# PEER layer of an encoder kernel: expert gathers taken singly, each row's halves in the two column groups, and the residual moved to match

## The edit

Gelu, weight, diagonal and sum are done for each gather as soon as its own dot product is there, and its slot is free after its own sum. The two 512-wide halves of a row go into column groups 0 and 1 of TensorE and so to partitions 0 to 63 and 64 to 127 of PSUM; gathers of even and odd number go to two banks. The accumulated tile therefore stands otherwise than the residual tile X: X is moved by sixteen SBUF-to-SBUF DMAs of 128 KB (four for each tile), issued by SyncE after the weight loads 6 to 9. The norm's sum of squares is made of two half sums, added across partitions by a small matmul with a matrix `both` and kept in columns of their own, and the output leaves in two DMAs for each tile. The rest of the kernel is unchanged.

```diff
@@ -220,8 +220,10 @@
 
 
         twice = [at((O_REP01, O_REP23)[t // 2] + (t % 2) * 2 * D, 2, D) for t in range(NT)]
-        spare = at(O_JUNK, D)
-        h2 = [spare if t == 2 else twice[t][:, 1] for t in range(NT)]
+        h2 = [at(O_JUNK, D) if t == 2 else twice[t][:, 1] for t in range(NT)]
+        spare = at(O_X + 3 * D, 2, 512)
+        xs = [at(O_X + (t - 1) * D if t else O_JUNK, 2, 512) for t in range(NT)]
+        gain = at(O_BC + 3 * D, 512)
         ring = [at(o, 2 * D) for o in O_SLOTS]
         wq_half = [at(O_WQ + half * D, KD, P) for half in range(2)]
         wq_early = [[at(O_SLOTS[5 + h] + half * D, KD, P) if h else wq_half[half] for half in range(2)]
@@ -255,7 +257,10 @@
         wexp = small_buf(4 * TOPK).rearrange("p (a j c) -> p a j c", a=4, c=2)
         nmx, tsum, tinv = small_buf(4), small_buf(4), small_buf(4)
         dg, onehot = at(O_DIAG, 4, HALF), at(O_DIAG + 4 * HALF, 2, TOPK, TOPK)
-        fold = at(O_DIAG + 4 * HALF + 512, HALF)
+        both = at(O_DIAG + 4 * HALF + 512, 2, HALF)
+        fold = both[:, 0]
+        ssh, rstdh = small_buf(2 * NT).rearrange("p (t c) -> p t c", t=NT), small_buf(2 * NT).rearrange("p (t c) -> p t c", t=NT)
+        sdh = small_buf(2 * NT).rearrange("p (t c) -> p t c", t=NT)
 
 
         perm_in, c_in, cols_in, const_in, up_in = (sem("perm_in"), sem("c_in"), sem("cols_in"),
@@ -310,8 +315,9 @@
         home = homes(UNITS * GATHERS)
         dots_done, gelu_done, weight_done, diag_ready = (sem("dots_done"), sem("gelu_done"),
                                                          sem("weight_done"), sem("diag_ready"))
-        pairs_summed, sums_taken, fold_ready = sem("pairs_summed"), sem("sums_taken"), sem("fold_ready")
+        rows_summed, sums_taken, fold_ready = sem("rows_summed"), sem("sums_taken"), sem("fold_ready")
         rope_ready, tinv_done = sem("rope_ready"), sem("tinv_done")
+        squares_ready, squares_summed, moved = sem("squares_ready"), sem("squares_summed"), sem("moved")
         ssf_ready, out_ready, out_written = sem("ssf_ready"), sem("out_ready"), sem("out_written")
 
         def linker(eng, own):
@@ -421,6 +427,16 @@
             copy_rows(3)
             copy_upper(3)
 
+            def move_x(t):
+                if t:
+                    sp.wait_ge(moved, 64 * t)
+                else:
+                    sp.wait_ge(copied[2], 64)
+                for half in range(2):
+                    for c in range(2):
+                        sp.dma_start(xs[t][half * HALF:(half + 1) * HALF, c],
+                                     X[c * HALF:(c + 1) * HALF, t, half * 512:(half + 1) * 512]).then_inc(moved, 16)
+
             for i in range(2 * PH):
                 h, half = (i // 2 + EARLY) % PH, i % 2
                 if i < 2:
@@ -428,10 +444,14 @@
                 else:
                     sp.wait_ge(half_query, i - 1)
                 sp.dma_start(wq_half[half], wpq_d[h, half]).then_inc(wq_in[half], 16)
+                if 6 <= i < 6 + NT:
+                    move_x(i - 6)
             for t in range(NT):
                 sp.wait_ge(out_ready, t + 1)
-                sp.dma_start(out_d[t * P:(t + 1) * P, :], X[:, t]).then_inc(out_written, 16)
-            sp.wait_ge(out_written, 16 * NT)
+                for half in range(2):
+                    sp.dma_start(out_d[t * P:(t + 1) * P, half * 512:(half + 1) * 512].rearrange("(c q) d -> q c d", c=2),
+                                 xs[t][half * HALF:(half + 1) * HALF]).then_inc(out_written, 16)
+            sp.wait_ge(out_written, 32 * NT)
 
 
         @block.gpsimd
@@ -483,7 +503,7 @@
                     j, c = g_n // 2, g_n % 2
                     slot, before, _ = home[m]
                     if before is not None:
-                        pool.wait_ge(pairs_summed, before // 2 + 1)
+                        pool.wait_ge(rows_summed, before + 1)
                     elif slot in (6, 7):
                         pool.wait_ge(early_query, 2 * (slot - 4))
                     elif slot == 8:
@@ -638,8 +658,12 @@
 
             for u in range(8):
                 act.wait_ge(bc_done, u + 1)
-                tell(a.activation(bcast[:, u // 2, (u % 2) * 512:(u % 2 + 1) * 512], ps[:, 4 + u % 4],
-                                  ACT.Copy), bc_evac)
+                if u < 6:
+                    tell(a.activation(bcast[:, u // 2, (u % 2) * 512:(u % 2 + 1) * 512], ps[:, 4 + u % 4],
+                                      ACT.Copy), bc_evac)
+                else:
+                    rows = slice((u - 6) * HALF, (u - 5) * HALF)
+                    tell(a.activation(gain[rows], ps[rows, 4 + u % 4], ACT.Copy), bc_evac)
 
 
             def copy_mixT(t):
@@ -695,38 +719,37 @@
                 tell(a.activation(etop[:, n % 4], tops[:, n % 4], ACT.Exp, bias=nmx[:, n % 4:n % 4 + 1],
                                   accum_out=tsum[:, n % 4:n % 4 + 1]), topk_exp)
 
-            def pair(n, j):
-
-                p = n * PAIRS + j
-                act.wait_ge(dots_done, 2 * p + 2)
-                tell(a.activation(agelu[:, n % 4, j], adot[:, n % 4, j], ACT.Gelu), gelu_done)
-                if j == 0:
+            def weigh(n, g):
+
+                m, j, c = n * GATHERS + g, g // 2, g % 2
+                act.wait_ge(dots_done, m + 1)
+                tell(a.activation(agelu[:, n % 4, j, c:c + 1], adot[:, n % 4, j, c:c + 1], ACT.Gelu), gelu_done)
+                if g == 0:
                     act.wait_ge(gates_ready, n + 1)
-                act.wait_ge(gelu_done, p + 1)
-                for c in range(2):
-                    tell(a.activation(wexp[:, n % 4, j, c:c + 1], agelu[:, n % 4, j, c:c + 1], ACT.Copy,
-                                      scale=gates[:, n % 4, j, c:c + 1]), weight_done)
-                if p == 0:
+                act.wait_ge(gelu_done, m + 1)
+                tell(a.activation(wexp[:, n % 4, j, c:c + 1], agelu[:, n % 4, j, c:c + 1], ACT.Copy,
+                                  scale=gates[:, n % 4, j, c:c + 1]), weight_done)
+                if m == 0:
                     act.wait_ge(fold_ready, 1)
-                if p >= 2:
-                    act.wait_ge(pairs_summed, p - 1)
-                for c in range(2):
-                    act.wait_ge(weight_done, 2 * p + c + 1)
-                    tell(a.activation(dg[:, 2 * (p % 2) + c], fold, ACT.Copy,
-                                      scale=wexp[:, n % 4, j, c:c + 1]), diag_ready)
+                if m >= 4:
+                    act.wait_ge(rows_summed, m - 3)
+                act.wait_ge(weight_done, m + 1)
+                tell(a.activation(dg[:, m % 4], fold, ACT.Copy, scale=wexp[:, n % 4, j, c:c + 1]), diag_ready)
 
             def square_sums(t):
 
-                act.wait_ge(pairs_summed, (t + 1) * PH * PAIRS)
+                act.wait_ge(rows_summed, (t + 1) * PH * GATHERS)
                 if t == 0:
-                    act.wait_ge(copied[2], 64)
+                    act.wait_ge(moved, 64 * NT)
                 else:
                     act.wait_ge(out_ready, t)
-                b0 = 2 * (t % 2)
-                link(a.activation(spare.rearrange("p (a b) -> p a b", a=2), ps[:, b0:b0 + 2], ACT.Square,
-                                  accum_out=ss[:, t:t + 1]))
-                link(a.activation(sd[:, t:t + 1], ss[:, t:t + 1], ACT.Sqrt, scale=1.0 / D, bias=eps),
-                     ssf_ready)
+                for c in range(2):
+                    tell(a.activation(spare[:, c], ps[:, 2 * (t % 2) + c], ACT.Square, accum_out=ssh[:, t, c:c + 1]),
+                         squares_ready)
+
+            def root_sums(t):
+                act.wait_ge(squares_summed, t + 1)
+                tell(a.activation(sdh[:, t], ps[:, 4, 0:2], ACT.Sqrt, scale=1.0 / D, bias=eps), ssf_ready)
 
             square_y(0)
             copy_mixT(2)
@@ -743,29 +766,34 @@
             copy_h2T(1)
             square_x(2)
             exp_top(1)
-            pair(0, 0)
+            weigh(0, 0)
+            weigh(0, 1)
             square_y(3)
-            pair(0, 1)
+            weigh(0, 2)
+            weigh(0, 3)
             copy_h2T(2)
             square_x(3)
-            for j in range(2, PAIRS):
-                pair(0, j)
-                if j == 4:
+            for g in range(4, GATHERS):
+                weigh(0, g)
+                if g == 9:
                     copy_h2T(3)
             for n in range(1, UNITS):
-                for j in range(PAIRS):
-                    pair(n, j)
-                    if j == 0 and n <= PH:
+                for g in range(GATHERS):
+                    weigh(n, g)
+                    if g == 1 and n <= PH:
                         if n == 1:
                             copy_query(0)
                         copy_query(2 * n - 1)
-                    if j == 1 and n + 1 < UNITS:
+                    if g == 3 and n + 1 < UNITS:
                         exp_top(n + 1)
-                    if j == 5 and n < PH:
+                    if g == 11 and n < PH:
```

(80 more changed lines are left out.)

## What the kernel has to compute

```python
def peer(h, w_peer_q, sub_keys_1, sub_keys_2, expert_u, expert_v):
    ...
    def one_block(xb):                      # 128 tokens
        qry = (xb @ w_peer_q).reshape(P, PEER_HEADS, PEER_DKEY)        # 8 heads, 2 x 128
        s1 = jnp.einsum('phd,nd->phn', qry[..., :half], sub_keys_1)
        s2 = jnp.einsum('phd,nd->phn', qry[..., half:], sub_keys_2)
        v1, i1 = lax.top_k(s1, PEER_TOPK)                              # 16
        v2, i2 = lax.top_k(s2, PEER_TOPK)
        ...
        top_s, pos = lax.top_k(cand_s, PEER_TOPK)
        eidx = jnp.take_along_axis(cand_i, pos, axis=-1)
        gates = jax.nn.softmax(top_s, axis=-1)
        u = expert_u[eidx]
        a = jnp.einsum('phkd,pd->phk', u, xb)
        w = gates * jax.nn.gelu(a, approximate=False)
        return jnp.einsum('phk,phkd->pd', w, expert_v[eidx])

# in reference(), after the token mixer:
h = rmsnorm(x, g_pre_ffn[l]) * (1.0 + sc2) + sh2
y = peer(h, w_peer_q[l], sub_keys_1[l], sub_keys_2[l], expert_u[l], expert_v[l])
x = x + gt2 * rmsnorm(y, g_post_ffn[l])
```

## Where the time went without the edit

| | |
|---|---|
| median of 3 runs | 1670.44 us (1669.96 to 1670.49) |
| profiled execution | 1669.32 us, its span 1667.5 us |
| TensorE matmul busy | 1153.3 us (69%) |
| VectorE busy | 1147.5 us (69%) |
| ScalarE busy | 554.7 us (33%) |
| GpSimd busy | 661.3 us (40%) |
| gathers (L495) | 512 issues, 545.29 MB on their queue, 78.0% of 16 engines' span |
| one gelu, weight, diagonal | 203, 287, 340 ns mean (L702, L707, L715) |
| first part of the chain of waits | DMA 41%, PE 29%, DVE 16%, ACT 7% |

### One profiled run, no edit

How to read it: one execution, slowest core, us unless ns; L and a number is a source line. 1 busy time by engine, 2 the same in 40 slices (tenths; PEclk the granted TensorE clock), 3 DMA queues, 4 the chain that set the end, 5 groups by cost and what they waited for, 6 DMA issues and landing times.

```text
span 1667.5 us, 14692 instructions
## 1 busy us (share of the span) xinstructions
PE 1153.3 (69%) x4344; PEld 439.5 (26%) x4344; DVE 1147.5 (69%) x2628; ACT 554.7 (33%) x1682; POOL 661.3 (40%) x578
## 2 busy tenths in 40 slices
PE   6999999976888777656555555555665655565564
PEld 3666356532222222211111111111111111111111
DVE  6897563565766666677777777777777777767754
ACT  4425422241432323333233323332322332323322
POOL 1532300023445344345444454445444434445441
PEclk9999999989999989977777877778677678778777
DMA  8961012389899999999999999999999999999994
GB/s 350 362 218 47 1 51 101 82 315 387 352 426 426 426 426 426 427 427 427 427 427 427 427 427 427 425 426 427 425 420 427 423 426 426 426 426 424 428 419 196
DMA packets 86560, 599.70 MB, mean 360 GB/s; under 512 B 9840, under 2 KB 10096, under 8 KB 17488
## 3 DMA queue, kind: packets, MB, share of 16 engines
q0 software_dynamic: 74880, 545.29, 78.0%
q1 hardware_dynamic: 11600, 53.47, 8.7%
HBM read 593.22 MB, written 2.10 MB: 357 GB/s over the span
## 4 chain that ended last, share of the span: by engine, by line
DMA 41%; PE 29%; DVE 16%; ACT 7%; issue 4%; POOL 3%; DVEq 0%; POOLq 0%; SPq 0%; ACTq 0%
DMA arena<-in_uv,arena 40%; PE ps L1124 15%; DVE arena L1488 6%; POOL arena L495 3%; PE ps L1078 3%; DVE arena L1183 3%; ACT arena L715 3%; PE ps L792 2%; PE ps L1036 2%; ACT arena L707 2%; PE ps L897 1%; ACT arena L702 1%; PE ps L1093 1%; PE ps L905 1%; PE ps L896 1%
## 5 line engine op out<-in xcount | busy, mean ns | idle before, releaser
L1124 PE MATMUL ps<-arena 128*64 128x512 f32 x2048 | 681.4, 802 | 474.3 <-ACT arena L715 474.1
L495 POOL DMA_INDIRECT arena<-in_uv,arena x512 | 594.4, 1161 | 856.8 <-PE ps L1124 618.6
L1488 DVE CUSTOM_DVE_ANT_0 arena<-arena 128x1024 f32<-128x1024 f32 x512 | 625.8, 1226 | 236.8 <-DMA arena<-in_uv,arena 229.6
L1124 PEld LDWEIGHTS ps<-arena 128*64 128x64 f32 x2048 | 153.6, 168 | 899.2 <-ACT arena L715 675.4
L702 ACT ACTIVATE arena<-arena 128x2 f32<-128x2 f32 x256 | 52.1, 203 | 865.0 <-DVE arena L1488 864.8
L715 ACT ACTIVATE arena<-arena 128x64 f32<-128x64 f32 x512 | 150.3, 340 | 0.6 <-ACT arena L707 0.4
L707 ACT ACTIVATE arena<-arena 128x1 f32<-128x1 f32 x512 | 123.0, 287 | 10.6 <-ACT arena L702 0.4
L1078 PE MATMUL ps<-arena 128*128 128x512 f32 (+1 forms) x256 | 118.0, 589 | 0.0
L1183 DVE CUSTOM_DVE_ANT_0 arena<-arena 128x1024 f32<-128x1024 f32 x48 | 66.8, 1446 | 2.1 <-DMA arena<-in_ada 1.9
L1078 PEld LDWEIGHTS ps<-arena 128*128 128x128 f32 x256 | 45.9, 198 | 73.0 <-issue 67.0
L453 POOL TENSOR_TENSOR wlo<-arena,whi 128x1024 fp32r<-128x1024 f32 x14 | 36.3, 2594 | 58.5 <-ACT whi L543 58.3
(11 more groups left out here) (220 smaller groups left out, 1179.1 us busy)
## 6 DMA issues: line engine op xcount, KB each, us to landing
arena<-in_ada SPq DMA_DIRECT2D x16, 1024.0 KB, 6.1
arena<-in_wpq SPq DMA_DIRECT2D x22, 512.0 KB, 7.8
arena<-in_win SPq DMA_DIRECT2D x18, 512.0 KB, 7.4
arena<-in_ada POOLq DMA_DIRECT2D x8, 1024.0 KB, 9.3
arena<-in_uv,arena POOLq DMA_INDIRECT x512, 18.3
arena<-in_wout SPq DMA_DIRECT2D x1, 4096.0 KB, 12.0
arena<-arena SPq DMA_DIRECT2D x13, 256.0 KB, 4.5
arena<-in_x SPq DMA_DIRECT2D x4, 512.0 KB, 7.4
```

The costliest lines, as they stand in the source:

```text
L495: g.indirect_dma_start(ring[slot], None, uv_d, bass.IndirectOffsetOnAxis(ap=eidx[:, n % 4, c, j:j + 1], axis=0),).then_inc(rows_in[slot], 16)
L1124: last = mm(ps[c * HALF:(c + 1) * HALF, 2 * (t % 2) + half], dg[:, 2 * (p % 2) + c], rows[:, D + half * 512:D + (half + 1) * 512], start=( ...
L1488: v.tensor_tensor_reduce(out=rows, in0=rows, in1=twice[t][:, c], scale=1.0, scalar=0.0, op0=ALU.mult, op1=ALU.add, accum_out=adot[:, n % 4 ...
```

## A guess before measuring

DMA engines were taken to bound the kernel from about 440 us to the last gather. Moves 5.3, less gaps 2 and 4.5, less end 0.6: about 2 us less than 1670, so 1668.5 us, range 1662.5 to 1675.

## Timing with the edit

About level: a run takes 0.44% more time than it did.

The changed kernel takes 1677.07 us (median of 8 runs, 1675.67 to 1678.63) against 1669.97 us before (median of 8 runs, the three of the table among them): ratio 1.0044, 95% interval 1.0033 to 1.0054, so 7.4 us slower. Its profiled execution has a span of 1675.2 us.

A forecast was written before the change was run, and what follows sets the result against it.

The forecast's parts named there:

- the price of the moves: Saturated stretch, beside the weight loads: 2.1 MB of residual moves, priced by bytes at 5.3 us, all on the path.
- the row size: Residual moves: their 2 KB rows might cost more than their bytes, say 8 us.
- its slower case: Gaps close less, held open by top-k and query block; moves cost 8 us against 3 recovered: 1675 us; slower 0.24.
- The gaps at the start: Idle DMA at first releases and around query projections: sooner slots take 2 us off the first, 4.5 off the second.
- the prediction's terms other than the moves: Savings of 2 us at the first releases, 4.5 around the query projections and 0.6 net after the last gather.
- the end: Last sum to output: halved sum and less work save about 1.4 us, extra steps return about 0.8; net 0.6 off.
- No gain in the saturated stretch: From about 440 us to the last gather: DMA-bound at 2.46 us a gather, so sooner free slots buy nothing.

## Looking back

### Why the prediction was wrong

It said 1668.5 us, 1662.5 to 1675, with a small gain or none; the kernel takes 1677.1 us and is 7.4 us slower.

**Main cause.** The sixteen moves of the residual (64 partitions of 2 KB each, SBUF to SBUF) made the difference. With them left out the changed kernel took 1662.7 us, 7.0 us less than the kernel before instead of 7.4 more, so they cost 14.4 us and everything else in the change gains 7.0. Added alone to the kernel before they cost 13.2 us (1683.8 us), which is a measurement of its own. Each of these is known to some 3 us.

**The step that failed: the price of the moves, taken by bytes.** The prediction rightly put them on the path, since the DMA engines are full there, and reckoned 2.1 MB at 369 to 427 GB/s, 5.3 us. That is what copies over all 128 partitions do cost: 5.2 us with 4 KB rows, and the same with 2 KB rows (1669.2 and 1669.0 us). Copies of the same bytes over 64 partitions gave 1676.4 us with 2 KB rows and 1675.6 us with 4 KB rows (all four without crossing to other partitions, so with the halves in the wrong places), some 12 to 13 us over the kernel without moves. So the row size, which the prediction named as the danger, does nothing here between 2 and 4 KB, and the span of partitions, which it did not look at, more than doubles the price. Even its slower case, 8 us for the moves, was far too cheap.

The trace shows what is lost. While the moves are under way the DMA engines show no idle time, and yet move 395 GB/s over 100 us instead of 426. The last three columns are the granted clock, the busy share of the DMA engines and GB/s; first the changed kernel, then the kernel before:

```profile
460.00:560.00 100.00, 76.11 (x256) 19.80 (x252) 60.79 (x157) 36.66 (x115) 38.13 (x34) 0.98 1.02 395
460.00:560.00 100.00, 82.72 (x292) 27.47 (x292) 69.39 (x178) 30.34 (x108) 47.62 (x40) 0.95 1.01 426
```

In these 100 us the kernel before moved 42.64 MB, and the changed one 39.47 MB, of which 2.10 are the moves: 5.27 MB less of gathers and weights, which is 12.4 us at 426 GB/s. The gathers that run beside the moves are slowed themselves: from 460 to 540 us their queue moved 28.51 MB in 90.0% of the engines' time, and before 32.17 MB in 95.3%; for 100% that would be 31.7 and 33.8 MB. A busy share counts the time in which a packet is on its engine, not bytes. The Trainium skill, "SBUF — State Buffer", section "Door 1: The DMA port swizzle", says that DMA bandwidth goes by the SBUF ports that the partitions reach, and that partitions 0 to 63 reach 8 of the 16. The runs agree as to the effect: with 64 partitions of 4 KB the slices of 2.5 us fell to 277 GB/s, with 128 partitions of 2 KB to no less than 410. That ports are what the packets wait for isn't visible in a trace; the runs show only the dependence on the partitions. To whether two DMAs can be issued to reach all ports, the Trainium skill, "SBUF — State Buffer", section "Can I just issue two DMAs to hit both halves?", answers no, and here the DMAs of both halves, issued together, dipped all the same.

**The gaps at the start: right.** Two gaps with idle DMA engines, 12.0 us between 350 and 440 us, were to shrink by 6.5 us, because a slot is free after its own gather's sum. With the moves left out they shrank to 3.6 us in the profiled execution, by 8.4; with the whole change to 6.7 us, by 5.3. The code up to 440 us is the same in those two, so single executions differ by some 3 us there; four more executions with that code, of the kernels with other copies, gave 4.3 to 5.5 us, a shrinking by 6.5 to 7.7. No run separates the sooner slots from the other finer steps. The run without moves gained 7.0 us in all, where the prediction's terms other than the moves come to 7.1. That this fits so well is in part luck, as one of these terms, the end, had the wrong sign.

**No gain in the saturated stretch: right.** The time of a gather from issue to landing rose from 18.3 to 22.4 us, for slots came free and gathers were issued sooner, into the same 426 to 427 GB/s. TensorE's matmul time rose from 1153 to 1233 us, at a mean granted clock of 0.83 instead of 0.84 of full speed. That cost nothing here, as the GB/s did not fall: even at half the clock a single sum took 2.0 us, against a gather each 2.46 us (1.05 MB at 427 GB/s).

**The end: wrong sign, small.** It was to be 0.6 us shorter and is 1.1 us longer in the profile, 14.2 us from the last dot product instead of 13.0. Two squares, two products and the hand-offs take 5.9 us from the last sum to the store's issue, 5.5 before, and the store takes 4.3 us instead of 3.0, of which its issue, now two DMAs of 0.6 us each, is 1.25 us instead of 0.33. The last sum took 1.67 us at a partly lower clock, where the half of 1.96 us was expected; without moves it was 1.08 us and the end 13.6 us. This longer end is part of the run without moves too, so what it gained elsewhere is 7.6 us rather than 7.0.

### What to carry to other kernels

When DMA engines are full, price an added copy by its partitions and not by its bytes alone: SBUF-to-SBUF copies of 2.1 MB cost 5.2 us over 128 partitions and 12 to 14 us over 64, and they take the difference from the transfers beside them. Judge a saturated stretch by GB/s next to the share: a share of 1.01 stood for 427 GB/s and one of 1.02 for 395. A finer hand-off is worth at most what the engines idle (here 12 us in one stretch at the start, of which it gave some 7), and a data layout that it asks for may cost more than that. Whether the halves can be brought to their new places by copies over all 128 partitions, for the 5.2 us, was not run.

### What the runs showed of the hardware

- Copies over 64 partitions cut the whole traffic of the 16 DMA engines to 323 to 348 GB/s with 2 KB rows (the first three of four dips, of some 8 us each), and down to 277 with 4 KB rows, in shorter dips; the cost was about the same, 1676.4 and 1675.6 us.
- In two profiled executions with copies over 64 partitions, that of the kernel before with the moves added and that with 4 KB rows, traffic also stayed at 377 to 404 GB/s for some 15 us after one of the dips. Both executions were the slowest of their kernel (1686.6 against a median of 1683.8 us, 1679.6 against 1675.6). The cause is open.
- Crossing from partitions 0 to 63 into 64 to 127 added little: 1676.4 us without it against 1677.1 with it, no more than the noise.
- After the last gathers' bulk had been moved, one engine's worth of traffic ran on: 26 GB/s, a sixteenth of 427, for some 10 us before the last row was there (kernel before, 1645 to 1655 us; the last two columns are the busy share of the DMA engines and GB/s).

```profile
1640.00:1645.00 5.00, 2.70 (x8) 0.71 (x8) 2.56 (x5) 1.18 (x5) 0.00 (x0) 0.74 0.64 269
1645.00:1650.00 5.00, 2.85 (x12) 0.48 (x8) 2.56 (x5) 1.18 (x5) 0.00 (x0) 0.92 0.06 26
1650.00:1655.00 5.00, 2.88 (x8) 0.62 (x8) 2.59 (x5) 1.18 (x5) 0.00 (x0) 0.77 0.05 21
```

A share of 0.06 is one engine of 16. Which engine it is, or whether it is always the same, these rows do not tell, and no run here was made to tell why it lags.
